# Attention interleaved with the gMLP projections, and the score tables cut to the window, in a hybrid diffusion layer

### Which function is being tuned?

```python
def in_projection(h, P):
    q, k, v, u, vb, ga, gb = jnp.split(h @ P['w_in'], SPLITS, axis=-1)      # 9216 columns, 2048 rows
    ...
def context_attention(q, k, v):          # dense over the 256 tokens of the sequence
    ...
def neighbourhood_attention(q, k, v, k_ctx, v_ctx, rpb):
    ...                                  # 16 rows x 64 columns of tokens, window 8 x 16, and all 512 context keys
        s_w = s_w + bias[None].astype(jnp.float32)
        s_w = jnp.where(col_mask[None, None, :, None, :], s_w, -jnp.inf)
        p = jax.nn.softmax(jnp.concatenate([s_w, s_c], axis=-1), axis=-1)
    ...
def spatial_gating(u, vb, ln_g, w_s, b_s):
    vn = layer_norm(vb, ln_g).reshape(B, N // CHUNK, CHUNK, N_GROUPS_B, GROUP_CH)
    s = jnp.einsum('gpq,bnqgc->bnpgc', w_s, vn) + b_s.T[None, None, :, :, None]
    return u * s.reshape(B, N, D_GMLP)

def merge_branches(o_a, u, vb, ga, gb, P):
    o_b = spatial_gating(jax.nn.gelu(u), jax.nn.gelu(vb), P['ln_v'], P['w_s'], P['b_s'])
    m = jax.nn.sigmoid(ga) * (o_a @ P['w_pa']) + jax.nn.sigmoid(gb) * (o_b @ P['w_pb'])
    return m @ P['w_o']
```

### What does the change do?

1. The gMLP's projections run inside attention. A generator `gmlp()` yields one matmul at a time; each context key tile takes 8 of them and each latent key tile 3 or 4, between its scores and its own P V. P V no longer runs one key tile behind. The score banks go from three to two, and the projections have two banks (6 and 7) instead of eight.
2. GELU is no longer one ScalarE function. It is a square on ScalarE, an operation on VectorE, a tanh on ScalarE and a second operation on VectorE, both of VectorE's reading PSUM; the factor one half is put into later steps. ScalarE's row sums and the squares on VectorE give way to `bn_stats` on VectorE. The layer norm of `gv` is made two half tiles at a time, behind the normalisation of an attention unit.
3. Latent key tiles 0, 4 and 5 are computed only for the queries whose window reaches them (384, 256 and 128 of 512), and the tables shrink from 3072 to 2304 columns a head. For that, the tiles of a core's second half of a sequence come in reverse order.
4. Slabs: the tables leave the ring for two places of their own; the gMLP's slabs come ahead of the tables of heads 2 to 7, and one gate slab (5120) before the last table.

```diff
+        slab_bias(0)
+        slab_bias(1)
+        G_ADA = [next(later) for _ in range(5)]
+        slab_ada(*G_ADA[0])
+        slab_in(4096)
+        slab_ada(*G_ADA[1])
+        slab_in(4608)
+        slab_ada(*G_ADA[2])
+        slab_in(3072)
+        slab_ada(*G_ADA[3])
+        slab_in(3584)
+        for h in range(2, 6):
+            slab_bias(h)
+        slab_ada(*G_ADA[4])
+        slab_bias(6)
+        slab_in(5120)
+        slab_bias(7)
...
+        WINDOW = [(0, 384), (0, 512), (0, 512), (0, 512), (256, 512), (384, 512)]
+        BIAS_AT = [0, 384, 896, 1408, 1920, 2176]
...
+            def gmlp():
+                turn[0] = 0
+                gmlp_ada(G_ADA[0])
+                yield
+                for si, c0 in enumerate((4096, 4608)):
+                    w, = slab_in_use(("win", c0))
+                    for t in range(8):
+                        ps = group_bank("dve", "gv", si, t)
+                        for k in range(16):
+                            mm = T.matmul(ps[:, :], lhsT=hT[:, k, t * 128:(t + 1) * 128], rhs=w[:, k, :], start=(k == 0), stop=(k == 15))
+                            if k < 15:
+                                yield
+                        mm.then_inc(*tick("pe", "gv", si, t))
+                        MIX.append(("gv", si, t))
+                        yield
...
             for u, (h, q0, q, kts) in enumerate(UNITS):
                 if q0 == 512:
                     bias, = slab_in_use(("bias", h))
-                behind = None
-                for i, (ka, va, ba) in enumerate(kts):
+                for i, (ka, va, j, a, b) in enumerate(kts):
                     n_ = nth[0]
                     nth[0] += 1
-                    ps = bank(n_ % 3, "act", "exp", n_)
-                    mm = T.matmul(ps[:, 0:q], lhsT=ka, rhs=qT[:, h, q0:q0 + q], start=True, stop=(ba is None))
-                    if ba is not None:
-                        mm = T.matmul(ps[:, 0:q], lhsT=identb, rhs=bias[:, ba, :], start=False, stop=True)
+                    ps = bank(n_ % 2, "act", "exp", n_)
+                    mm = T.matmul(ps[:, a:b], lhsT=ka, rhs=qT[:, h, q0 + a:q0 + b], start=True, stop=(j is None))
+                    if j is not None:
+                        mm = T.matmul(ps[:, a:b], lhsT=identb, rhs=bias[:, 0, BIAS_AT[j]:BIAS_AT[j] + b - a], start=False, stop=True)
                     mm.then_inc(*tick("pe", "S", n_))
-                    if behind:
-                        pv(*behind)
-                    behind = (u, i, n_, q, va, i == len(kts) - 1)
-                pv(*behind)
+                    MIX.append(("S", n_))
+                    if q0 < 512:
+                        some(8)
+                    else:
+                        m = n_ - 32
+                        some((m + 1) * 264 // 80 - m * 264 // 80)
+                    pv(u, i, n_, a, b, va, i == len(kts) - 1)
...
+            def gelu_square(i, g):
+                act.wait_ge("pe", *g)
+                if i >= 3:
+                    act.wait_ge("dve", "gelu", i - 3)
+                A.activation(out=tmp[i % 3], in_=banks[BK[g]][:, :], func=AF.Square, scale=0.044715 ** 0.5).then_inc(
+                    *tick("act", "gsq", i))
+
+            def gelu_tanh(i):
+                act.wait_ge("dve", "inner", i)
+                A.activation(out=tmp[i % 3], in_=tmp[i % 3], func=AF.Tanh, scale=(2 / np.pi) ** 0.5).then_inc(*tick("act", "tanh", i))
...
+            for ev in MIX:
+                if ev[0] == "S":
...
                     A.activation(out=pt[n_ % 3][:, a:b], in_=banks[BK[("exp", n_)]][:, a:b], func=AF.Exp).then_inc(
                         *tick("act", "exp", n_))
...
+                if ev[0] != "unit" and owed:
+                    gelu_tanh(i - 1)
+                    owed = False
+                if ev[0] in ("gv", "gu"):
+                    gelu_square(i, ev)
+                    i, owed = i + 1, True
...
+            def gelu_inner(i, g):
+                dve.wait_ge("act", "gsq", i)
+                V.scalar_tensor_tensor(out=tmp[i % 3], in0=tmp[i % 3], scalar=1.0, in1=banks[BK[g]][:, :], op0=ALU.add,
+                                       op1=ALU.mult).then_inc(*tick("dve", "inner", i))
...
+                V.scalar_tensor_tensor(out=dst, in0=tmp[i % 3], scalar=1.0, in1=banks[BK[g]][:, :], op0=ALU.add,
+                                       op1=ALU.mult).then_inc(*tick("dve", "gelu", i))
+                mark("dve", *g)
+                if g[0] == "gv":
+                    dve.wait_ge("dve", "gelu", i)
+                    V.bn_stats(out=BNS[:, g[2], g[1] * 6:(g[1] + 1) * 6], in_=dst).then_inc(*tick("dve", "bn", *g[1:]))
...
+                if ev[0] == "unit":
+                    u = ev[1]
+                    h, q0, q, _ = UNITS[u]
+                    dve.wait_ge("pe", "pv", ends[u])
+                    V.reciprocal(out=rc[:, 0:q], in_=banks[4 + u % 2][:, 0:q]).then_inc(*tick("dve", "rc", u))
+                    dve.wait_ge("dve", "rc", u)
+                    V.tensor_tensor(out=qT[:, h, q0:q0 + q], in0=banks[2 + u % 2][:, 0:q], in1=rc[:, 0:q],
+                                    op=ALU.mult).then_inc(*tick("dve", "oa", u))
+                    dve.wait_ge("dve", "oa", u)
+                    for t, hf in to_norm[:2]:
+                        layer_norm(t, hf)
+                    to_norm = to_norm[2:]
+                elif ev[0] in ("gv", "gu"):
+                    gelu_inner(i, ev)
+                    i, owed, age = i + 1, ev, 0
```

More of the change, by code:

```diff
@@ L164, in emit_program @@
         junk = bf(66 * KB, 2048)
-        tmp = [f32(70 * KB + i * 2 * KB, 512) for i in range(3)]
+        tmp = [f32(71 * KB, 512), f32(73 * KB, 512), f32(113 * KB, 512)]
+        tmp2 = tmp[:2] + [f32(68 * KB, 512)]
         junkH = bf(180 * KB, 2048)
@@ L172, in emit_program @@
         pt = [bf(108 * KB + i * KB, 512) for i in range(3)]
-        rc = [f32(112 * KB + i * 2 * KB, 512) for i in range(2)]
+        rc = f32(111 * KB, 512)
         kcT = bf(116 * KB, NH * 512).rearrange("p (h t) -> p h t", t=512)
@@ L234, in emit_program, with slab_bias @@
         slab_ada(*QKV_ADA[2560][1])
[L235 to L242, removed]
+        def slab_bias(h):
+            slab(("bias", h), (biasT_d[h].rearrange("p (k n) -> p k n", k=1), 0, 1, 2304))
+        slab_bias(0)
[15 more added lines that the diff above has]
+        slab_bias(7)
         def slab_p(name, cq):
@@ L287, in emit_program @@
         ring = [18, 34, 50]
-        turn16 = 2
+        turn16 = 1
         for key, _ in SLABS:
@@ L459, in pool_program @@
                     pool.wait_ge("pe", "slab", k)
+                if key == ("bias", 1):
+                    pool.wait_ge("pe", "kc", 7)
+                    pool.wait_ge("pe", "k", 7, 0)
+                if key == ("win", 512):
+                    pool.wait_ge(PLACE[("ada", 0, 3)][1], "landed", ("ada", 0, 3))
                 if key == ("wpa", 0):
@@ L484, in pool_program @@
                     G.dma_start(out=VC, in_=cv_d.rearrange("(t p) f -> p t f", p=128)).then_inc(*tick("vc", "in", n=16))
-                if key == ("win", 4096):
+                if key == ("ada",) + M_ADA[(0, 0)]:
+                    pool.wait_ge("pe", "slab", ("bias", 6))
                     G.dma_start(out=wsT, in_=wsT_d).then_inc(*tick("ws", "in", n=16))
@@ L677, in pe_program, with group_bank, gmlp_ada @@
             pe.wait_ge("vc", "in")
+            def group_bank(engine, *group):
+                return bank(next_bank([6, 7]), engine, *group)
+            def gmlp_ada(ms):
+                n = ADA_NO[ms]
+                w, = slab_in_use(("ada",) + ms)
+                ps = group_bank("dve", "ada", n)
+                for r in range(4):
+                    for q in range(4):
+                        mm = T.matmul(ps[32 * q:32 * q + 32, :], lhsT=csb[:, 4 * q + r, :], rhs=w[:, 4 * q + r, :],
+                                      start=(r == 0), stop=(r == 3))
+                mm.then_inc(*tick("pe", "ada", n))
+                slab_done(("ada",) + ms)
+                MIX.append(("ada", ms))
@@ new lines, in gmlp_ada_small @@
+            def gmlp_ada_small(ms):
+                n = ADA_NO[ms]
+                pe.wait_ge("dve", "ada", n)
+                ps = group_bank("dve", "adaT", n)
+                for j in range(4):
+                    mm = T.matmul(ps[:, 2 * j:2 * j + 2], lhsT=rtile[:, j * 128:(j + 1) * 128], rhs=sel, start=True, stop=True)
+                mm.then_inc(*tick("pe", "adaT", n))
+                MIX.append(("adaT", ms))
+            def gmlp():
[13 more added lines that the diff above has]
+                        yield
+                        if t == 0:
+                            gmlp_ada_small(G_ADA[si])
+                            yield
+                    slab_done(("win", c0))
+                    gmlp_ada(G_ADA[1 + si])
+                    yield
+                for si, c0 in enumerate((3072, 3584)):
+                    w, = slab_in_use(("win", c0))
+                    for j in range(4):
```

(82 more changed lines are left out.)

156 lines of the change are left out of this document (61 added, 95 removed).

### Where does the old version spend its time?

The page is one execution under the profiler, slowest core; times in us unless marked ns, Lnnn a source line. Parts: engine busy times, 40 slices in busy tenths (PEclk is TensorE's granted clock), DMA queues, the critical chain, the costliest instruction groups (busy, mean ns, idle before and its releaser), DMA issues.

```text
span 2058.0 us, 22175 instructions; the slowest of 8 cores (2047.8 to 2058.0 us)
## 1 busy us (share of the span) xinstructions
PE 1858.2 (90%) x8955; PEld 873.9 (42%) x9124; DVE 453.9 (22%) x748; ACT 339.6 (17%) x683; POOL 138.1 (7%) x141
## 2 busy tenths in 40 slices
PE   0546999787998999999899999999999999999998
PEld 0423554322444444444455444444444444444443
DVE  0421221443144121221356210100101010011024
ACT  1300211254321111011154200000000000011010
POOL 1100000001000001000001000000000000000000
PEclk9877999788999999999999999999999999999999
DMA  9999579628999877889575965556666552654747
GB/s 228 148 156 178 93 119 148 104 46 114 124 132 147 125 111 109 125 126 172 105 182 143 123 80 68 70 71 82 82 82 82 69 74 46 97 95 71 126 100 265
DMA packets 230996, 237.76 MB, mean 116 GB/s; under 512 B 3632, under 2 KB 218736, under 8 KB 226288
## 3 DMA queue, kind: packets, MB, share of 16 engines
q0 software_dynamic: 219248, 182.72, 64.6%
q1 hardware_dynamic: 10496, 45.22, 6.6%
q10 hardware_dynamic: 1152, 8.39, 1.0%
HBM read 398.03 MB, written 21.00 MB: 204 GB/s over the span
## 4 chain that ended last, share of the span: by engine, by line
PE 84%; DMA 10%; DVE 2%; issue 2%; another core or an unknown queue 2%; ACT 1%; POOL 0%; DVEq 0%; ACTq 0%; POOLq 0%
PE bank L543 57%; PE bank L826 15%; DMA big<-w_ada 5%; DMA big<-w_in 5%; PE bank L544 4%; PE bank L597 1%; DVE big L1177 1%; PE bank L524 1%; PE bank L685 1%; PE bank L536 1%; DMA big<-w_o 1%; PE bank L686 1%; PE bank L697 1%; PE bank L781 1%
## 5 line engine op out<-in xcount | busy, mean ns | idle before, releaser
L543 PE MATMUL bank<-big 128*128 128x512 bf16 x5686 | 1303.3, 378 | 29.7 <-DMA big<-w_in 14.8
L543 PEld LDWEIGHTS bank<-big 128*128 128x128 bf16 x5818 | 569.3, 98 | 699.9 <-issue 39.6
L826 PE MATMUL bank<-big 128*128 128x512 bf16 x1380 | 302.6, 379 | 2.7 <-DVE big L1326 1.2
L826 PEld LDWEIGHTS bank<-big 128*128 128x128 bf16 x1408 | 137.7, 98 | 167.6 <-issue 1.7
L1326 DVE TENSOR_TENSOR big<-bank,big 128x512 bf16<-128x512 f32 x88 | 60.9, 692 | 540.3 <-PE bank L544 538.3
L544 PE MATMUL bank<-big 128*128 128x512 bf16 x422 | 159.1, 377 | 0.9
L1014 ACT ACTIVATE big<-bank 128x512 f32<-128x512 f32 x88 | 52.5, 597 | 542.1 <-PE bank L544 542.1
L524 PE MATMUL bank<-big 128*32 128x512 bf16 x384 | 31.1, 453 | 104.8 <-DMA big<-w_ada 104.8
L1038 DVE COPY big<-bank 128x512 f32<-128x512 f32 x24 | 16.6, 690 | 326.3 <-PE bank L524 326.1
L969 ACT ACTIVATE big<-bank 128x512 bf16<-128x512 f32 x64 | 38.2, 597 | 287.6 <-PE bank L544 287.6
L1338 DVE TENSOR_TENSOR big<-bank,big 128x512 f32<-128x512 f32 x32 | 22.1, 691 | 237.7 <-ACT big L1021 229.9
(11 more groups left out here) (128 smaller groups left out, 809.4 us busy)
## 6 DMA issues: line engine op xcount, KB each, us to landing
big<-w_ada POOLq DMA_DIRECT2D x24, 2048.0 KB, 24.5
big<-w_in POOLq DMA_DIRECT2D x18, 2048.0 KB, 32.5
big<-w_gate POOLq DMA_DIRECT2D x22, 1024.0 KB, 11.7
big<-w_up POOLq DMA_DIRECT2D x22, 1024.0 KB, 15.8
big<-w_down POOLq DMA_DIRECT2D x14, 1408.0 KB, 11.9
big<-xin SPq DMA_DIRECT2D x2, 4096.0 KB, 33.6
big<-xin SPq DMA_DIRECT2D x8, 1024.0 KB, 6.0
x1s<-big ACTq DMA_DIRECT2D x8, 1024.0 KB, 4.8
```

The costliest lines, as they stand in the source:

```text
L543: T.matmul(ps, lhsT=lhs(k), rhs=rhs(k), start=(k == 0), stop=False)
L826: mm = T.matmul(ps[:, :], lhsT=actT[t // 4][:, k0 + k, (t % 4) * 128:(t % 4 + 1) * 128], rhs=w[:, k, :], start=(kk == 0 and k == 0), stop= ...
```

### What were the times without the change?

| | before |
|---|---|
| time, median of 3 runs | 2057.69 us (2056.36 to 2064.34) |
| profiled execution, its own time | 2059.08 us |
| profiled execution, span of the slowest core | 2058.0 us |
| granted TensorE clock, mean of the span | 0.965 |
| PE busy | 1858.2 us (90%) |
| DVE busy | 453.9 us (22%) |
| ACT busy | 339.6 us (17%) |
| moved by DMA | 237.76 MB |
| share of the chain that ended last: PE, DMA, DVE | 84%, 10%, 2% |

### Faster or slower?

Change in run time: +4.0%.

The kernel became slower: 2141.97 us (median of 4 runs, 2141.2 to 2145.3) against 2060.24 us, ratio 1.040 (95% interval 1.0373 to 1.0426), 82 us more. The forecast was 2045 us, range 2013 to 2072.

A forecast was written before the change was run, and what follows sets the result against it. Before, VectorE bound the context units and late slabs held TensorE behind attention. Work of 184 us plus losses of 22, 6, 19 and 22 made 253, 3 less; with 6 and 3 us also saved, about 12: 2045 us, range 2013 to 2072.

The forecast's parts named there:

- TensorE has 184 us of work in the stage.: Attention with the gMLP's projections: 111 us projections, about 10 context attention, 62 less 10 latent attention, about 11 modulation.
- Two slabs arrive late, 22 us.: Start of the filled stage: the first two 2.1 MB slabs, at about 145 GB/s, hold TensorE about 22 us.
- In the context units VectorE needs 4.5 us a unit against 4.1: 6 us with the modulation.: Context units: VectorE's reciprocal, product, GELU passes and statistics exceed TensorE's work, costing 6 us including modulation.
- In the latent units P V behind its own scores loses 0.3 us a full key tile, 19 us; GELU passes behind a reciprocal hold the tanh and the exponential, 22 us.: Latent units: P V waits cost 19 us; eight GELUs behind reciprocal and layer norm cost 22 us.
- A slow clock after the late slab, 3 us less than before.: Behind attention, TensorE's slow clock following the late slab goes, saving 3 us.
- The mixing's wait for the layer norm goes, 6 us.: At the spatial mixing, the wait for the layer norm disappears, saving 6 us.
- The way named for a slower end: Exponentials queue behind square and tanh, 0.4 us more on 80 tiles, near 2077 us; chance of slower 0.27.

### Why was the prediction wrong?

The forecast was 2045 us; the kernel went from 2060 to 2142 us. It missed the sign. (A context unit is one head of one 256-token sequence, two key tiles; a latent unit one head over 512 queries, ten key tiles; P V is the product with V behind a key tile's scores. The stage runs from the first attention scores to the spatial mixing.)

**The main cause: the projections' PSUM banks are emptied through VectorE.** After the change each group of 16 projection matmuls is evicted (its bank emptied for the next group) by a square on ScalarE, a pass on VectorE, a tanh on ScalarE and a second pass on VectorE, from two PSUM banks, and VectorE's program has the attention unit's reciprocal (1.76 us for 256 queries, 3.36 for 512), product and layer norms ahead of those passes. With the whole chain replaced by one ScalarE operation (GELU left out), and order, two banks, interleaving and slabs unchanged, the ratio to the kernel before went from 1.040 to 0.994 (0.9915 to 0.9968), some 95 us; TensorE's wait for the second pass, 48 us in all, was gone (0.2 us for a bank was left). With the projections put behind attention again and GELU in four steps kept, the ratio was 1.008: it is GELU through VectorE inside attention that costs most, not GELU in four steps alone and not interleaving alone.

Point by point:

- *"TensorE has 184 us of work in the stage."* A count, 512 projection matmuls at 0.21 us and the rest. For the context units the runs agree: with the ScalarE eviction two context key tiles with their 16 projections passed in 4.1 us, as the count has it.
- *"Two slabs arrive late, 22 us."* The cause was right, the size low: 19.2 us for the first modulation slab and 9.8 for the first of w_in, 29 us. The slabs were not later than forecast (in at 402.6 us on the slowest core; the sum has about 407). It was attention that began 15 us earlier, and so waited longer.
- *"In the context units VectorE needs 4.5 us a unit against 4.1: 6 us with the modulation."* This is the step that failed. It added up VectorE's operations and took the sum for the time. The sum was right (1.76, 0.42 and three of 0.69 us, 4.25 a unit), but units took 7 us and more: VectorE idled 2.60 us waiting for P V, the last 1.06 of them with a finished tanh and a full bank behind it in program order; then it made the reciprocal and the product first, and TensorE idled 2.86 us for that bank. The sum of the waits for the second pass is 48 us where 6 stood. With that pass moved one key tile's scores earlier in VectorE's order, the context units fell by 17 us (148 to 130) and the ratio from 1.040 to 1.028; a unit then took 5.36 us, in which VectorE's 4.23 us of work and 0.82 us of waiting for the tanh form one chain. So the order is a part, the chain through two engines the rest.
- *"In the latent units P V behind its own scores loses 0.3 us a full key tile, 19 us; GELU passes behind a reciprocal hold the tanh and the exponential, 22 us."* Both mechanisms were there, 28.4 us in all where 41 stood. The first was mis-sized: 0.19 us at 28 tiles, 5.3 us. (By its own terms the loss is 1.32 less 0.93, 0.39 us, on 56 full tiles, 22 us.) The second was near: six waits of 2.3 to 4.6 us behind a held tanh, 23.0 us. With P V put back one tile behind in these units, 28.4 became 20.0 us, and the ratio 1.035 (1.0309 to 1.0396), not told apart from 1.040 (1.0373 to 1.0426). The place of P V in these units is a small part.
- *"A slow clock after the late slab, 3 us less than before."* It was the other way. The granted clock was 0.87 in the context units, once their slabs were in, and 0.88 in the latent ones, where before it was 0.59 in the context units, 0.98 in the latent units and 0.97 in the projections. Stalls of 1.9 to 6.9 us came again and again, and behind them TensorE ran at 1.2 instead of 2.4 GHz: eight matmuls took 3.26 us in place of 1.89. Waits named in the profile sum to 127 us in the 357 us from the first scores to the mixing on the slowest core; with 184 us of work some 45 us are left over, and 305 us at 0.87 to 0.88 explain up to 38 of them (an estimate: the share of clock missing, times the stretch). The Trainium skill ("TensorE: Matmul & The Clock Gate", section "A second HAM failure mode: psum-queue depth-cycling") describes a kernel whose short idle gaps between matmul groups, as it cycles through PSUM banks, make the clock swing while the median matmul keeps its length, so that the throughput drops; the trace agrees: the median projection matmul is still 0.38 us long (the mean 0.44 in the first two slabs), and the clock rose from 0.87 to 0.97 when the ScalarE eviction took the gaps out of the context units.
- *"The mixing's wait for the layer norm goes, 6 us."* The 6.2 us were misread. In the kernel before they are seven waits of up to 1.0 us inside the mixing, each for VectorE's addition that empties one of the mixing's own banks; the layer norm's last pass stood at 609.90 us, 34 us ahead of the mixing. The change doesn't touch them, and they stayed (4.5 us). And 17 us of new waits came ahead of the mixing: 8.5 us for the last modulation's copy, behind a reciprocal and two layer norms on VectorE, and 8.6 us for the mixing's matrices, whose transfer is now issued behind a 2 MB slab. With the projections behind attention again that last wait was 20.0 us, and TensorE waited 19 us for the second GELU pass: together as much as the 39 us by which the stretch from attention to the mixing was longer than before (there the 15 us of late slabs were gone, and 12 us of waits for the modulation's operations and a bank had come). An earlier start of attention and shorter latent units gave part of it back, which left 17 us (0.8%). Neither wait was isolated by a run of its own; they are read from the trace.
- *The way named for a slower end* was the exponential queueing behind square and tanh, to 2077 us. It was the wrong engine: the exponential's waits were smaller than the sum itself had them, and the price was on the projections' own banks, 48 us, which the prediction's 2077 us did not have.

In sum the stage was forecast at 253 us and took 350 (medians of the cores), with 15 us given back by an earlier start of attention that the prediction did not see.

**Was the filled stage the right one?** With all projections in the latent units the context units fell from 148 to 49 us, the latent ones rose from 179 to 229, and the time was 1.5% above before. The context units, where VectorE was busy 30.98 of 36 us already, were the worse place. Two causes lie together in that: with the projections there TensorE also waited 29 us for their first slabs, and nothing parts the two. And the better place is not a gain while the banks go through VectorE: TensorE waited 31 us for the second GELU pass there too, and 24 us for the exponential in the context units, whose P V now followed its scores with nothing between.

What stays open: how much of the 95 us is VectorE's load, how much its order, how much two banks against eight (the two changes of order together gave back 1.9 of the 4.6 percent). A third projection bank wasn't tried (attention holds the other six), nor an order in which both GELU passes stand ahead of the reciprocal, nor GELU as one ScalarE function inside attention.

### What carries over to other kernels?

Before matmuls are put into an idle engine's gaps, look at who evicts them. If it is the engine that made the gaps (here VectorE, 86% busy in the stage to be filled), its program order decides when banks come free: write down for one period which instruction stands ahead of each eviction and what that one waits for. A sum of busy times per engine is a floor; with two banks and a chain over three engines the period was 7 to 9 us where the sums said 4.1 and 4.25. And a stall is paid again in clock: where it recurs every few us, count the matmuls behind it at the lower rate.

### What did the runs show of the hardware?

- In a stretch of 123 us in which TensorE waited 14 times, 1.9 to 4.4 us each, the granted clock was 0.87; with VectorE out of the eviction, and those waits gone, it was 0.97 in the same units.
- A reciprocal over 512 columns took 3.36 us and over 256 columns 1.76 us on VectorE; a pass of two operands over 512 took 0.69 us, `bn_stats` over 512 as much.
- The mixing's matrices (256 KB as bf16), issued 1.15 us behind a 2 MB slab in the same queue, landed 18.1 us after their issue. They held TensorE for 8.6 us in the kernel after and for up to 21.2 us in the experiments.
